# GpSimd adds up the squares of the x tiles at five stage heads, and TensorE sums two tiles in place of eight

## The edit

GpSimd adds the squares of tiles 0 to 6 into one tile, each add waiting for ScalarE's square and for the add before it. TensorE no longer sums a tile ahead of its passes; behind the 72 passes it sums GpSimd's total and the last tile's squares. The waits by which ScalarE reuses its tiles of squares are now on GpSimd's count, and the lists of tiles gain one entry for the total.

```diff
     def tensor(self, pe):
...
         banks = [chip.dense.fill(pe) for _ in self.units]
         for k in range(KD):
-            if self.sq:
-                norm_sum(chip, pe, k, self.sq)
             pe.wait_ge(chip.sem("x_lo"), k + 1)
             for bank, (_, b0, nk) in zip(banks, self.units):
                 split_passes(chip, pe, self.split, bank, b0, k, nk, (self.hi(k), self.lo(k)))
+        if self.sq:
+            total, sq = self.sq[0], self.sq[1:]
+            pe.wait_ge(chip.sem("sum_ready"), KD - 2)
+            pe.matmul(chip.psum[NORM_BANK], chip.c("ones"), total, start=True, stop=False).then_inc(chip.sem("sums_ready"), 1)
+            pe.wait_ge(chip.sem("sq_ready"), KD)
+            pe.matmul(chip.psum[NORM_BANK], chip.c("ones"), sq[(KD - 1) % len(sq)], start=False, stop=True).then_inc(
+                chip.sem("sums_ready"), KD - 1)
+
+    def gather(self, pool):
+
+        chip = self.chip
+        if self.sq:
+            total, sq = self.sq[0], self.sq[1:]
+            pool.wait_ge(chip.sem("sq_ready"), 1)
+            for k in range(1, KD - 1):
+                pool.wait_ge(chip.sem("sq_ready"), k + 1)
+                pool.tensor_tensor(total, sq[0] if k == 1 else total, sq[k % len(sq)], ALU.add).then_inc(chip.sem("sum_ready"), 1)
+                pool.wait_ge(chip.sem("sum_ready"), k)
 
     def scalar(self, act, a):
-        chip, split, sq = self.chip, self.split, self.sq
+        chip, split, sq = self.chip, self.split, (self.sq or [])[1:]
...
             if sq:
                 if k >= len(sq):
-                    act.wait_ge(chip.sem("sums_ready"), k - len(sq) + 1)
+                    act.wait_ge(chip.sem("sum_ready"), max(1, k - len(sq)))
                 act.activation(sq[k % len(sq)], chip.x(k), ACT.Square).then_inc(chip.sem("sq_ready"), 1)
...
# the stages: input, gated, late
-    arrival = Arrival(..., sq if added else None, added)
+    arrival = Arrival(..., [chip.t(33)] + sq if added else None, added)
-    arrival = Arrival(..., gate + conv, added)
+    arrival = Arrival(..., up + gate + conv, added)
-    xsq = [chip.t(LQ + 2 + i) for i in range(4)]
+    xsq = [chip.t(LQ + 2 + i) for i in range(5)]
# each of them, on GpSimd
+            arrival.gather(pool)
```

More of the change, by code:

```diff
@@ L912, in input_stage @@
     split = Split(chip, stream, u0, u1, pairs_of(chip.t_r, DZS + 2 + KD, 4), group=GROUP)
-    arrival = Arrival(chip, split, u0, lambda k: chip.s("pre_mix", k), hi, lo, r, sq if added else None, added)
+    arrival = Arrival(chip, split, u0, lambda k: chip.s("pre_mix", k), hi, lo, r, [chip.t(33)] + sq if added else None, added)
     with nc.Block() as block:
@@ L2102, in glu_stage @@
     gains = [chip.s("post_ffn", k) for k in range(KD)]
-    arrival = Arrival(chip, split, u0, lambda k: chip.s("pre_ffn", k), chip.o_r, chip.h_r, xr, gate + conv, added)
+    arrival = Arrival(chip, split, u0, lambda k: chip.s("pre_ffn", k), chip.o_r, chip.h_r, xr, up + gate + conv, added)
     with nc.Block() as block:
@@ L2112, in _ @@
                 sp.wait_ge(chip.sem("small_in"), 16)
+        @block.gpsimd
+        def _(pool):
+            arrival.gather(pool)
         @block.tensor
```

## The program it belongs to

```python
def rms_norm(x, g):
    xf = x.astype(jnp.float32)
    y = xf * lax.rsqrt(jnp.mean(xf * xf, axis=-1, keepdims=True) + EPS)
    return (y * g).astype(x.dtype)

# first_block, for each layer l
    h = rms_norm(x, pre_mix_g[l])
    z = h @ w_in[l]
    ...
    x = x + rms_norm(mix, post_mix_g[l])
    h = rms_norm(x, pre_ffn_g[l])
    y = conv_glu_ffn(h, ffn_w_gate[l], ffn_w_up[l], ffn_conv_w[l], ffn_w_down[l])
    x = x + rms_norm(y, post_ffn_g[l])
# second_block: h = rms_norm_2(x, a_norm[l]); proj = h @ a_w_in[l]
#               kv = rms_norm_2(x, kv_norm) @ w_kv_shared
```

## Where the time went without the edit

| | |
|---|---|
| time, median of 3 | 2458.42 us (2453.63 to 2459.02) |
| profiled execution | 2458.08 us, span 2456.2 us |
| mean granted TensorE clock | 0.969 of full |
| PE busy | 2292.9 us, 93% of the span |
| DVE busy | 1204.7 us, 49% |
| ACT busy | 910.1 us, 37% |
| POOL busy | 76.9 us, 3% |
| sums with the ones matrix (L808) | 192 matmul records, 93.8 us; 28.3 us idle ahead of them |

### One profiled run, no edit

How to read it: one execution, slowest core, us unless ns; L and a number is a source line. 1 busy time by engine, 2 the same in 40 slices (tenths; PEclk the granted TensorE clock), 3 DMA queues, 4 the chain that set the end, 5 groups by cost and what they waited for, 6 DMA issues and landing times. The chain is left out here.

```text
span 2456.2 us, 35342 instructions
## 1 busy us (share of the span) xinstructions
PE 2292.9 (93%) x14436; PEld 1577.7 (64%) x14436; DVE 1204.7 (49%) x2132; ACT 910.1 (37%) x1632; POOL 76.9 (3%) x52
## 2 busy tenths in 40 slices
PE   6999998899999989999898999998999988999898
PEld 4664444488888666544346888886876556977456
DVE  4633345476662384244446666424446763524344
ACT  3423333433332333233344333324254553314453
POOL 4000001000000040000000000000000000000000
PEclk8999999999999999999999999999999989999699
DMA  4111110122222110111102222213211002221000
GB/s 168 52 33 48 61 36 35 35 103 87 102 87 102 69 69 29 43 52 53 35 28 76 86 103 86 103 69 107 89 69 52 35 20 84 98 94 67 1 1 35
DMA packets 23921, 159.79 MB, mean 65 GB/s; under 512 B 3025, under 2 KB 3665, under 8 KB 4945
## 3 DMA queue, kind: packets, MB, share of 16 engines
q1 hardware_dynamic: 23760, 157.53, 18.0%
HBM read 155.43 MB, written 2.10 MB: 64 GB/s over the span
## 5 line engine op out<-in xcount | busy, mean ns | idle before, releaser
L654 DVE TENSOR_TENSOR arena_r<-ring,arena_r 128x512 fp32r<-128x512 f32 x428 | 298.2, 705 | 510.7 <-ACT arena_r L645 506.5
L645 ACT ACTIVATE arena_r<-ring 128x512 fp32r<-128x512 f32 x428 | 266.7, 632 | 653.6 <-PE banks L695 619.2
L693 PE MATMUL banks<-oT_r,arena_r 128*128 128x512 f32 x1024 | 426.7, 417 | 24.2 <-DVE arena_r L884 14.6
L695 PE MATMUL banks<-oT_r,arena_r 128*128 128x512 f32 x1024 | 408.2, 399 | 0.0
L694 PE MATMUL banks<-hT_r,arena_r 128*128 128x512 f32 x928 | 368.6, 397 | 0.0
L729 PE MATMUL banks<-hT,ring 128*128 128x512 f32 x544 | 262.7, 611 | 0.0
L693 PE MATMUL banks<-arena_r,arena_r 128*128 128x512 f32 x592 | 244.1, 412 | 9.6 <-DVE arena_r L685 9.6
L693 PEld LDWEIGHTS banks<-oT_r,arena_r 128*128 128x128 f32 x1024 | 194.8, 190 | 86.2 <-DVE arena_r L884 16.9
L694 PE MATMUL banks<-arena_r,arena_r 128*128 128x512 f32 x624 | 247.9, 397 | 0.0
L695 PE MATMUL banks<-arena_r,arena_r 128*128 128x512 f32 x592 | 233.4, 394 | 0.0
L695 PEld LDWEIGHTS banks<-oT_r,arena_r 128*128 128x128 f32 x1024 | 194.6, 190 | 47.4
(11 more groups left out here) (377 smaller groups left out, 3069.8 us busy)
## 6 DMA issues: line engine op xcount, KB each, us to landing
ring<-weights SPq DMA_DIRECT2D x142, 1024.0 KB, 4.7
xT<-x_features SPq DMA_DIRECT2D x2, 1024.0 KB, 6.1
arena<-memory SPq DMA_DIRECT2D x2, 1024.0 KB, 4.7
y_features<-xT SPq DMA_DIRECT2D x8, 256.0 KB, 2.0
const<-constants SPq DMA_DIRECT2D x1, 1088.0 KB, 7.6
const<-constants SPq DMA_DIRECT2D x1, 512.0 KB, 8.4
arena<-positions SPq DMA_DIRECT2D x1, 256.0 KB, 2.6
small<-small_vectors SPq DMA_DIRECT2D x2, 68.5 KB, 6.3
```

The source lines that it names most:

```text
L645: act.activation(hi, self.stream.block(b, n), ACT.Copy).then_inc(self.chip.sem("hi_ready"), 1)
L654: vec.tensor_tensor(lo[:, 0:n * P], self.stream.block(b, n), hi[:, 0:n * P].bitcast(F32), ALU.subtract).then_inc(self.chip.sem("lo_ready"), 1)
L693: pe.matmul(out, w_hi, hi, start=k == 0, stop=False)
L695: ins = pe.matmul(out, w_lo, hi, start=False, stop=k == nk - 1)
```

## Expected

TensorE was taken to set the pace where the change acts; 2 x 1.2 + 2 x 2.7 + 3.7 - 5 x 0.8 = 7.5 us off 2458.42 us gave 2451 us, range 2444 to 2460.

## Measured

Change in run time: +0.3%.

The changed kernel takes 2465.37 us (median of 8; 2464.49 to 2468.96) against 2458.86 us of the kernel before (2453.63 to 2461.13): a ratio of 1.003, 95% interval 1.0019 to 1.0041. It is slower by about 6.5 us where 7.5 us less were forecast.

The account below looks back on a forecast made before the run.

Parts of the forecast that it names:

- The removed sums: At each stage head, seven of eight sums leave TensorE's pace, freeing up to 6.0 us; two return, costing 1.7 us.
- The tail: Behind a head's passes: 3.93 us from last sum to next unit in gated stages, 2.4 late, 1.7 plus 0.6 at input.
- VectorE beside GpSimd: In a head's second half, GpSimd's adds overlapping VectorE's work on the same tiles lose an estimated 0.8 us a head.
- The other side named: In heads, 3.5 us new idle lowers TensorE's clock, VectorE delays passes 2 us each; about 2464 us; slower chance 0.12.

## Afterwards

### Why the prediction was wrong

The main cause of the slower time: GpSimd's adds hold up VectorE, and VectorE makes the low parts that TensorE needs for each x tile. Each of the 30 adds made one VectorE instruction with two tiles in SBUF as inputs wait until the add had ended: typically 1.77 us in place of 0.74 us. The changed kernel without the adds (the mean square taken from two tiles) took 2446.31 us, with them 2465.37 us: the adds cost 19.1 us, more than the 11.9 us that the kernel without them saved against 2458.23 us before. The forecast without its term for GpSimd came to 11.5 us, so the other terms together came out close, in part by luck, since two of them were off by about 3 to 4 us in opposite ways. The late place of the two sums cost another 8 us, which the forecast had charged: with them ahead of the last tile's passes and the adds kept, the kernel took 2457.37 us, no faster than before.

**The removed sums, forecast 6.0 us at each of five stage heads (eight x tiles with nine passes each) less 1.7 us for the two that stay: near.** Without the adds, and with the two sums ahead of the last tile's passes, the kernel took 2437.39 us against 2458.23 us, 20.8 us less, or 4.2 us a head in the mean, where the terms give 4.3. With the sums behind the passes and no adds, the passes themselves took 26.2 us less in the five heads, where the forecast has 30.

**The tail, the way from the last sum to the next unit, now with idle TensorE: right in its length, charged too high.** It is 3.92 us in the gated stage after the change, 3.93 us before. The forecast did not take off that TensorE already spent 1.0 us between the last pass and the next unit there, and in the input stage the two sums and the tail together took 1.3 us, not 2.3. In the five heads the ways to the next unit grew by 15.5 us, where the forecast charged 18.4. By its terms the late place of the sums would cost 2 x 3.08 + 2 x 1.55 + 0.6 = 9.9 us against sums ahead of the last tile's passes; measured, it costs 8.0 us with the adds and 8.9 us without.

**VectorE beside GpSimd, forecast 0.8 us a head, 4 us in all: this step failed.** It measured 19 to 20 us. The forecast said that VectorE's lead over TensorE covers most of the hold in the first half of a head, and put 0.8 us on the second half without working it out from rows. The lead covered the hold only at TensorE's old pace. With the adds put beside the old sums, the kernel took 2459.82 us (ratio 1.0003, 0.9993 to 1.0013), though VectorE was held just as long: TensorE waited 0.26 us ahead of the sixth of the eight tiles in the first gated head. Taking the sums out lets TensorE finish a tile's nine passes in about 2.1 us where it needed 2.95, so it runs up to VectorE, and then every microsecond of the hold counts: 3.04 us of waiting ahead of the sixth tile in the changed kernel, 0.91 us without the adds. Over the four heads in which VectorE also adds to x, the passes take 16.6 us longer with the adds than without, worked out from the starts of the passes in both traces; in the fifth, where VectorE has little to do, 0.7 us. That is nearly all of the 17.9 us between the spans of these two traces.

The reading behind it was a mean. In the kernel before, seven VectorE instructions of one line took 687 ns in the mean with GpSimd idle and 1119 ns with GpSimd busy, which reads like a slowdown of 1.6. Singly, the seven beside GpSimd took 0.68 us three times, 1.09, 1.15, 1.76 and 1.79 us. The trace of before already shows the hold, for instance here:

```profile
894.66 1.55 POOL L943 TENSOR_TENSOR hT<-xT,arena 128x512 f32<-128x512 f32 x1
...
894.99 1.76 DVE L654 TENSOR_TENSOR arena_r<-ring,arena_r 128x512 fp32r<-128x512 f32 x1
```

The VectorE instruction ends at 896.75, about 0.55 us after GpSimd's. Those of 1.15 and 1.79 us end in the same way behind a GpSimd instruction of the same line. The one of 1.09 us lies beside a TENSOR_SCALAR of GpSimd and ends before it; what held it is open.

**The other side named, a lowered clock with VectorE holding the passes back by 2 us a head, ending at 2464 us: this is what came**, and the forecast gave a slower kernel a chance of 0.12. The traces with and without the adds divide the 16.6 us. The ways from one tile's last pass to the next tile's first grew by 2.3, 2.4, 2.4 and 3.4 us in the four heads that add to x, 10.5 us together. The other 6.1 us are slower passes inside the tiles: 0.1 us in the first gated head, where the clock stayed up, and 1.5 to 2.5 us in each of the other three, where it fell for the sixth tile, in two of them for the seventh too. In the second gated head that tile took 4.01 us at a granted clock of 0.50, against 2.20 us at 1.00 in the first. This part belongs to the hold too: without the adds the wait ahead of the sixth tile was 0.6 or 0.9 us, and the clock stayed at 1.00 from the third tile of these heads on. The passes behind the gated stage's tail, where TensorE idles 2.90 us, ran at a granted clock of 0.70 over 5.70 us, with the adds and without them; what that costs is part of the price of the late place.

Putting this term right nearly closes the sum: 7.5 us less was forecast with 4 us for the hold; with 19 to 20 us in its place it comes to about 8 us more than before, where 6.5 us more was measured.

On why VectorE waits, rather than slows: the page "SBUF — State Buffer" of the Trainium skill, section "Who interferes with whom", says that a VectorE instruction with two SBUF inputs contends with a GpSimd instruction that reads SBUF, not with one that only writes it. The section "Summary: rules for kernel authors" of the same page adds that the one that starts second is fully blocked until the first is done. The reading and the writing agree with this case: one VectorE instruction beside each add ended 0.55 us after it, and with memsets in place of the adds none lasted over 0.752 us and the time, 2446.79 us, is that without adds (2446.31 us). The blocking agrees too, in both directions: the other VectorE instructions kept their time and the adds beside them grew, to 2.24 us where two went ahead. Which of the two engines goes first can't be told from the recorded starts alone, since one of those two began 0.42 us behind the add's.

### What to carry to other kernels

Work moved to an idle engine is free only if the engine it runs beside is not held by it: look at single instructions in a stretch where both run, not at the mean of a group, and ask whether the busy engine's output is what the bottleneck waits for. A lead of one engine over another is measured at the present pace; when the change makes the bottleneck faster, the lead is the first thing that it uses up. And a reduction whose result is needed behind a run of passes belongs ahead of the last of them, so that its latency runs under work that is there anyway: here that alone was worth 8 to 9 us.

### What the runs showed of the hardware

The hold between the two engines lasts until the end of the add and is no even slowdown: of the 54 VectorE instructions beside the 30 GpSimd adds of two 128 x 512 float32 tiles, 30 lasted 1.34 to 1.87 us and ended 0.55 us after the add, and 24 kept their 0.68 to 0.75 us. Beside a GpSimd memset of the same tile all 50 lasted 0.68 to 0.75 us.

The length of a wait alone does not tell what TensorE's clock does behind it. A wait of 3.04 us left the clock up at one head (2.20 us for the tile behind it). One of 3.09 us in the same place, a layer later, was followed by 4.01 us at half clock, and a shorter one, of 2.81 us in the input stage, by a tile of 3.64 us at a granted clock of 0.56.
